# Down and cross-output products in plain fp32 on halves of the array, with the feed-forward sums folded before they are turned

### What does this kernel compute?

```python
c = rmsnorm_2(h, g_cross[l])
m = rmsnorm_2(mem, g_mem[l])
h = h + memory_cross_attention(c, m, w_q_cross[l], w_kv_cross[l], w_o_cross[l])  # ... o @ w_o: (512) -> (1024)

f = rmsnorm_2(h, g_ffn[l])
gt, up = jnp.split(f @ w_gate_up[l], 2, axis=-1)       # 1024 -> 2 x 2816
h = h + (jax.nn.silu(gt) * up) @ w_down[l]             # 2816 -> 1024
return rmsnorm_2(h, g_final)
```

### What does the change do?

The units of w_down and w_o_cross are no longer rounded and split. TensorE reads them raw in `direct_product`, as plain fp32 matmuls with 64 columns of stationary operand, even k-tiles into result partitions 0 to 63 and odd ones into 64 to 127. Their raw slots are free once TensorE has used them, and the ring of six counts only the split units. For a gate-up block ScalarE copies the sum to SBUF; VectorE adds the two partition halves into `folded` (two additions of 64x256), and two fp32 matmuls of 128 columns against a scaled identity turn it. The product of SiLU and up stays in fp32, in three buffers, and its split is gone, as is that of the cross-attention result.

```diff
+HALVES = (slice(0, OWN), OWN_ROWS)
+DIRECT = ('dn', 'oc')
...
-    f_hl = place("f_hl", [P, 2, 2, 2, OWN], X_AT + kb(9), F32R)
+    f_prod = place("f_prod", [P, 3, 2, OWN], X_AT + kb(8.5))
+    folded = place("folded", [P, 2, 256], X_AT + kb(10))
+    ident_rs = place("ident_rs", [P, P], kb(15))
...
-        free.append((slot, ("w_split", u), last_unit))
+        free.append((slot, ("w_used" if u in direct else "w_split", u), last_unit))
...
+        def direct_product(key, lhs, wait, ps=None, first=True, final=True):
...
+            for u, kk in blocks[key]:
+                pe.wait_ge(*done("w_raw", u))
+                raw = raw_view(u).rearrange("p (k n) -> p k n", k=kk)
+                pe.wait_ge(*done(*wait))
+                for j in range(kk):
+                    ins = nc.tensor.matmul(ps[HALVES[j % 2], :], lhs(k), raw[:, j, :], start=(first and k < 2),
+                                           stop=(final and k >= total - 2), skip_group_check=True)
+                    k += 1
...
-            own_product(("oc", b), lambda k: yc_hl[:, k], wait=lambda k: ("yc_split",))
+            direct_product(("oc", b), lambda k: yc[:, k, :], ("yc",))
...
-            turn(("gu", i), [(("gu", i), 512)], by=fold_rs)
+            ps = take(("T", "gu", i))
+            pe.wait_ge(sems["folded"], at("folded", i, 1))
+            for f in range(2):
+                ins = nc.tensor.matmul(ps[:, f * P:(f + 1) * P], folded[:, i % 2, f * P:(f + 1) * P], ident_rs[:, :],
+                                       start=True, stop=True)
...
-                own_product(("dn", i, b), lambda k: f_hl[:, i % 2, k], wait=lambda k: ("f_split", i), ps=sums[b],
-                            first=(i == 0), final=(i == FFN - 1))
+                direct_product(("dn", i, b), lambda k: f_prod[:, i % 3, k, :], ("f_prod", i), ps=sums[b],
+                               first=(i == 0), final=(i == FFN - 1))
...
+            nc.scalar.activation(stage_of(("gu", i)), ps, ACT.Copy).then_inc(sems["staged_act"],
+                act.mark("staged_act", i))
...
-            nc.scalar.activation(f_hl[:, i % 2, :, 0, :], f_prod[:, :, :], ACT.Copy).then_inc(sems["f_hi"],
-                act.mark("f_hi", i))
...
+            for r, (here, other) in enumerate((HALVES, HALVES[::-1])):
+                cols = slice(r * 256, (r + 1) * 256)
+                v.tensor_tensor(folded[here, i % 2, :], ps[here, cols], whole_[other, cols], ALU.add).then_inc(
+                    sems["folded"], dve.mark("folded", i, r, frees=("gu", i)))
...
-            split_lo(("f_split", i), f_hl[:, i % 2, :, 1, :], f_prod[:, :, :], f_hl[:, i % 2, :, 0, :])
```

More of the change, by code:

```diff
@@ L97 @@
     "act_exp", "act_sq", "alpha_exp", "alpha_in", "angles", "attn_bias", "c_copied", "c_hi", "c_norm",
-    "c_split", "const", "cumulated", "decay", "dve_step", "exps", "f_hi", "f_prod", "f_silu",
-    "f_split", "gains", "gate", "gate_in", "gla_intra", "gla_kend", "gla_kinv", "gla_state", "gla_y", "half_squares",
-    "k2_copied", "k_copied", "k_normed", "k_roped", "k_rs", "ke_copied", "km_copied", "ln_den",
+    "c_split", "const", "cumulated", "decay", "dve_step", "exps", "folded", "f_prod", "f_silu",
+    "gains", "gate", "gate_in", "gla_intra", "gla_kend", "gla_kinv", "gla_state", "gla_y", "half_squares", "head_rs",
+    "k2_copied", "k_copied", "k_normed", "k_roped", "ke_copied", "km_copied", "ln_den",
     "load_gains", "load_mem", "load_place_sg_b", "load_small",     "load_x0", "load_x1", "load_x2", "load_x3", "lr_copied", "m_hi", "m_split", "mem_n", "merged", "mg_hi",
@@ L105 @@
     "pc_exp", "pct", "pool_step", "probs", "probs_act", "probs_t", "probs_tv", "psum_ready", "pt2", "q2_copied",
-    "q_copied", "q_normed", "q_roped", "q_rs", "qc_copied", "qkT", "qk_copied", "result", "result_act", "sgu_y", "silu_g",
-    "silu_m", "sincos", "softplus", "staged", "stored", "sv_gelu", "sv_normed", "to_end", "u_gelu", "v2_copied",
+    "q_copied", "q_normed", "q_roped", "qc_copied", "qkT", "qk_copied", "result", "result_act", "sgu_y", "silu_g",
+    "silu_m", "sincos", "softplus", "staged", "staged_act", "stored", "sv_gelu", "sv_normed", "to_end", "u_gelu", "v2_copied",
     "v_copied", "vm_copied", "vmem_copied", "w_hi", "w_split", "w_split_dve", "w_used", "ws_masked",
     "wst_copied", "x", "x_half", "x_hi", "x_rs", "x_split", "x_squares", "xn", "xn_act", "y_hi", "y_split", "ya_hi",
-    "ya_split", "yc_hi", "yc_split", "ys_hi", "ys_split",
+    "ya_split", "yc", "ys_hi", "ys_split",
 ] + [f"w_raw{slot}" for slot in range(RRING + MORE_SLOTS + LATE_SLOTS + LAST_SLOTS + TEMP_SLOTS + OLD_SLOTS + FFN_SLOTS) if
@@ L279, in program @@
     pct = place("pct", [P, 4, P], kb(65))
-    yc_hl = place("yc_hl", [P, CH, 2, OWN], kb(67), F32R)
+    yc = place("yc", [P, CH, OWN], kb(67))
     m_hl = place("m_hl", [P, 2, DK, MEM], A_AT + kb(16), F32R)
@@ L300, in program @@
     f_silu = place("f_silu", [P, 2, OWN], X_AT + kb(8))
-    f_prod = place("f_prod", [P, 2, OWN], X_AT + kb(8.5))
-    f_hl = place("f_hl", [P, 2, 2, 2, OWN], X_AT + kb(9), F32R)
+    f_prod = place("f_prod", [P, 3, 2, OWN], X_AT + kb(8.5))
+    folded = place("folded", [P, 2, 256], X_AT + kb(10))
+    ident_rs = place("ident_rs", [P, P], kb(15))
     w_more = place("w_more", [P, MORE_SLOTS, UNIT], kb(73))
@@ L441, in program, with ring_row, ring_before @@
     n_units = len(units)
+    direct = {u for key, ids in blocks.items() if key[0] in DIRECT for u, _ in ids}
+    split_units = [u for u in range(n_units) if u not in direct]
+    turn_of = {u: i for i, u in enumerate(split_units)}
+    def ring_row(u):
+        return turn_of[u] % HRING
+    def ring_before(u):
+        return split_units[turn_of[u] - HRING] if turn_of[u] >= HRING else None
     def unit_view(ring, u, kk, n):
-        return ring[:, u % HRING, 0:kk * n].rearrange("p (k n) -> p k n", k=kk)
+        return ring[:, ring_row(u), 0:kk * n].rearrange("p (k n) -> p k n", k=kk)
     slots, slot_sem = [], []
@@ L874, in own_product @@
             c.marks[("w_used", u)] = c.marks[("psum_ready",) + key]
+        def direct_product(key, lhs, wait, ps=None, first=True, final=True):
+            if ps is None:
+                ps = take(key)
+            total = sum(kk for _, kk in blocks[key])
+            k = 0
+            for u, kk in blocks[key]:
[6 more added lines that the diff above has]
+                    k += 1
+                done_units[0] += 1
+                if k < total:
+                    ins.then_inc(sems["w_used"], pe.mark("w_used"))
+                    c.marks[("w_used", u)] = c.marks[("w_used",)]
+            ins.then_inc(sems["psum_ready"], ready(key))
+            c.marks[("w_used", u)] = c.marks[("psum_ready",) + key]
         def turn(key, parts, by=fold):
@@ L881, in turn @@
             for part_, n in parts:
-                pe.wait_ge(sems["staged"], at("staged", *part_))
+                pe.wait_ge(*done("staged", *part_))
                 for f in range(n // P):
@@ L1029, in ffn_turn @@
             pe.wait_ge(sems["own_fold"], at("own_fold", "ffn"))
-            turn(("gu", i), [(("gu", i), 512)], by=fold_rs)
+            ps = take(("T", "gu", i))
[3 more added lines that the diff above has]
+                                       start=True, stop=True)
+            ins.then_inc(sems["psum_ready"], ready(("T", "gu", i)))
         def ffn_down(i, halves=range(2)):
             for b in halves:
-                own_product(("dn", i, b), lambda k: f_hl[:, i % 2, k], wait=lambda k: ("f_split", i), ps=sums[b],
-                            first=(i == 0), final=(i == FFN - 1))
+                direct_product(("dn", i, b), lambda k: f_prod[:, i % 3, k, :], ("f_prod", i), ps=sums[b],
+                               first=(i == 0), final=(i == FFN - 1))
                 c.bank[("dn", i, b)] = c.bank[("down", b)]
@@ L1059, in round_until @@
                 u = rounded[0]
+                rounded[0] += 1
+                if u in direct:
+                    continue
                 _, kk, n_, _ = units[u]
                 act.wait_ge(*done("w_raw", u))
-                if u >= HRING:
-                    act.wait_ge(*done("w_used", u - HRING))
-                nc.scalar.activation(w_hi[:, u % HRING, 0:kk * n_], raw_view(u),
+                if ring_before(u) is not None:
+                    act.wait_ge(*done("w_used", ring_before(u)))
+                nc.scalar.activation(w_hi[:, ring_row(u), 0:kk * n_], raw_view(u),
                     ACT.Copy).then_inc(sems["w_hi"], act.mark("w_hi", u))
-                rounded[0] += 1
         def bank_of(*key, look=None):
@@ L1228, in _ @@
                     round_until(blocks[("wog", l, 0)][0][0] + (1 if name == "k" else 3))
-                act.wait_ge(sems[name + "_rs"], at(name + "_rs", l))
+                act.wait_ge(sems["head_rs"], at("head_rs", name, l))
                 for b in range(2):
@@ L1430, in _, with put_on_stage @@
         ps = bank_of("cpv")
```

(67 more changed lines are left out.)

### What did one profiled run look like?

How to read it: one execution, slowest core, us unless ns; L and a number is a source line. 1 busy time by engine, 2 the same in 40 slices (tenths; PEclk the granted TensorE clock), 3 DMA queues, 4 the chain that set the end, 5 groups by cost and what they waited for, 6 DMA issues and landing times.

```text
span 793.0 us, 9880 instructions; the slowest of 8 cores (786.2 to 793.0 us)
## 1 busy us (share of the span) xinstructions
PE 725.3 (91%) x3507; PEld 581.1 (73%) x3507; DVE 516.7 (65%) x974; ACT 426.0 (54%) x751; POOL 130.7 (16%) x85
## 2 busy tenths in 40 slices
PE   4999999979999899999997998979979998699994
PEld 3888787868646799878786844779858886577773
DVE  5995664593365526136459166569898867599997
ACT  4434464675253433346467354366687464478773
POOL 0876232002031055413200220000000000000000
PEclk9999999998999999999998899989989787678887
DMA  8842122122022053203344304766697998799990
GB/s 243 125 143 81 47 74 80 54 81 77 1 48 52 0 146 105 79 30 80 81 103 113 91 1 122 210 208 183 159 301 234 294 285 254 224 270 289 282 280 22
DMA packets 73490, 110.03 MB, mean 139 GB/s; under 512 B 7150, under 2 KB 37858, under 8 KB 73442
## 3 DMA queue, kind: packets, MB, share of 16 engines
q1 hardware_dynamic: 73442, 109.41, 49.9%
HBM read 109.13 MB, written 0.26 MB: 138 GB/s over the span
## 4 chain that ended last, share of the span: by engine, by line
PE 58%; DVE 22%; ACT 10%; issue 7%; DMA 0%; DVEq 0%; ACTq 0%
PE psum L625 37%; DVE w_lo L1472 7%; ACT w_hi L1064 5%; PE psum L865 2%; PE psum L589 2%; PE psum L867 2%; PE psum L759 2%; PE psum L654 2%; PE psum L819 2%; PE psum L656 2%; PE psum L655 2%; PE psum L818 2%; PE psum L765 1%; PE psum L839 1%; DVE stage L2007 1%
## 5 line engine op out<-in xcount | busy, mean ns | idle before, releaser
L2231 POOL TENSOR_TENSOR w_lo<-w_raw,w_hi 128x1024 fp32r<-128x1024 f32 (+3 forms) x43 | 99.6, 2337 | 276.6 <-ACT w_hi L1064 276.6
L625 PE MATMUL psum<-a_hl,w_hi 128*128 128x512 f32 (+2 forms) x480 | 140.7, 380 | 2.8 <-DVE a_hl L1530 2.8
L625 PE MATMUL psum<-w_hi,a_hl 128*128 128x512 f32 (+2 forms) x432 | 134.6, 393 | 2.4 <-DVE a_hl L1530 2.4
L625 PEld LDWEIGHTS psum<-w_hi,a_hl 128*128 128x128 f32 x432 | 94.5, 233 | 13.9 <-POOL w_lo L2231 1.8
L625 PEld LDWEIGHTS psum<-a_hl,w_hi 128*128 128x128 f32 x480 | 89.5, 195 | 18.8 <-DVE a_hl L1530 2.3
L625 PE MATMUL psum<-a_hl,w_lo 128*128 128x512 f32 (+2 forms) x240 | 90.8, 378 | 0.0
L625 PE MATMUL psum<-w_lo,a_hl 128*128 128x512 f32 (+2 forms) x216 | 84.6, 392 | 0.0
L1064 ACT ACTIVATE w_hi<-w_raw 128x1024 fp32r<-128x1024 f32 (+3 forms) x72 | 71.7, 1026 | 15.4 <-DMA w_raw<-in_w_in 9.8
L625 PEld LDWEIGHTS psum<-w_lo,a_hl 128*128 128x128 f32 x216 | 50.3, 233 | 5.1
L625 PEld LDWEIGHTS psum<-a_hl,w_lo 128*128 128x128 f32 x240 | 46.8, 195 | 7.6
L865 PE MATMUL psum<-w_hi,own_hl 128*128 128x512 f32 x96 | 45.3, 472 | 3.4 <-DVE own_hl L1528 1.9
(11 more groups left out here) (353 smaller groups left out, 1522.6 us busy)
## 6 DMA issues: line engine op xcount, KB each, us to landing
w_raw<-in_w_in SPq DMA_DIRECT2D x33, 512.0 KB, 4.9
w_raw<-in_w_out SPq DMA_DIRECT2D x14, 512.0 KB, 4.8
a_raw<-in_w_gate_up SPq DMA_DIRECT2D x26, 256.0 KB, 8.9
w_late<-in_w_gate_up SPq DMA_DIRECT2D x16, 256.0 KB, 8.2
w_late<-in_w_down SPq DMA_DIRECT2D x8, 512.0 KB, 11.9
w_more<-in_w_in SPq DMA_DIRECT2D x7, 512.0 KB, 7.6
w_ffn<-in_w_gate_up SPq DMA_DIRECT2D x14, 256.0 KB, 8.5
w_raw<-in_w_in SPq DMA_DIRECT2D x7, 448.0 KB, 4.7
```

Of the source, the lines that this page charges most:

```text
L625: ins = nc.tensor.matmul(ps, lhs, rhs, start=(first and k == 0 and i == 0), stop=(final and k == total - 1 and i == 2))
L2231: g.tensor_tensor(w_lo[:, u % HRING, 0:kk * n_], raw_view(u), w_hi[:, u % HRING, 0:kk * n_].bitcast(F32), ALU.subtract).then_inc(sems["w_s ...
```

### How fast was the old version?

| what | value |
|---|---|
| time, median of 3 runs (range) | 793.88 us (793.27 to 794.57) |
| profiled execution | 795.06 us, slowest core's span 793.0 us |
| TensorE, VectorE, ScalarE busy | 725.3, 516.7, 426.0 us |
| mean granted clock of the slowest core | 0.923 |
| from 720 to 740 us: TensorE, VectorE, ScalarE busy | 19.76, 19.90, 14.86 us of 20 |
| from 720 to 740 us: granted clock, DMA share, rate | 0.81, 0.98, 293 GB/s |
| the eight matmul records of one turn (L884, at 703.41 us) | 1.17 us |
| last record of a down matmul ends | 782.93 us |

### What was predicted before the run?

VectorE bounds the loop before, TensorE after: some 0.9 us less over nine periods, about 8 us, of which 7 are kept because transfers set a floor of about 784 us; predicted 787 us, range 782 to 793.

### What happened to the run time?

The edit saved 1.0% of the run time.

| | before | with the change |
|---|---|---|
| time, median (range) | 793.62 us (793.27 to 794.57), 4 runs | 784.98 us (784.04 to 787.76), 4 runs |
| ratio to before, 95% interval | | 0.9895 (0.9869 to 0.9921) |
| profiled execution / span of its slowest core | 795.06 / 793.0 us | 784.95 / 783.2 us |
| TensorE, VectorE, ScalarE busy | 725.3, 516.7, 426.0 us | 715.4, 486.1, 404.0 us |

The change is 8.6 us faster.

The account below looks back on a forecast made before the run.

Parts of the forecast that it names:

- VectorE sets the pace before the change: Feed-forward loop: VectorE is busy 19.93 of 20 us, and the chain takes its stage copy every 7.93 us, once per block.
- VectorE would then need some 5.6 us a period: Feed-forward loop: VectorE loses some 3.4 us of work, gains additions of about 0.9 us, and needs some 5.6 us a period.
- Down as four plain fp32 products takes 2.1 to 2.5 us a block: Down product on TensorE: four plain fp32 products of 512 columns, halves running together, take 2.1 to 2.5 us.
- The stated way to a slower kernel: Down product: halves do not run together, four products need 4.2 us, period 8.9 us, time 803 us; chance of slower 0.13.
- The turn: Transposing a gate-up block's sum on TensorE: falls from 1.17 to about 0.5 us.
- TensorE's period is 6.8 to 7.2 us: Feed-forward loop: TensorE becomes the limit at 6.8 to 7.2 us a period, some 0.9 us less over nine periods.
- The transfers end near 772 us and set a floor of about 784 us: Weight transfers, 99% busy: end near 772 us; last down product at about 774 plus a 10 us tail gives about 784.
- Of 8 us I keep 7: Whole kernel: the loop saves about 8 us, the transfers limit that, and 7 us are kept.
- The last down product: End of the feed-forward loop: the last down product can end at about 774 instead of 783 us.
- the tail: Work after the last down product: 10 us, counted in the floor of about 784 us.

### Why was the prediction right?

787 us was forecast, in a range of 782 to 793, and 784.98 was measured. The main cause of the gain is that VectorE, which set the pace of the feed-forward loop with six weight splits for each of eleven blocks, was relieved of the two splits of the down weights. The time from one block to the next, the period, fell from 7.93 us on VectorE to 7.21 us on TensorE (6.24 on cores with the full clock). How far that reaches is set by the weight transfers, which take over as the limit towards the end.

- *VectorE sets the pace before the change.* Right. Cutting 20 of the 22 down loads to half left the kernel before at a ratio of 1.0000 (0.9989 to 1.0011), so it didn't wait for transfers, though they were 99% busy. With the down product put back on split weights and the rest of the change kept, the period is 8.36 us and the kernel slower than before (1.0027, 1.0006 to 1.0048). The forecast that VectorE would then need some 5.6 us a period was a little low, and its own terms give 5.4 (7.93 less 3.4 plus 0.9): VectorE is busy 5.9 us in a period of 7.21. As VectorE is no longer the limit, this costs nothing.
- *Down as four plain fp32 products takes 2.1 to 2.5 us a block, since products on two halves of the array run together.* Right: 2.26 us at a granted clock of 0.81 and 1.87 at 1.00. With neighbours put on the same half it was 3.58 us at 1.00, and the period 7.97 us. The forecast had read this from four short matmuls of the cross attention's scores, which took 1.28 us. The stated way to a slower kernel, halves that don't overlap at 803 us, is what that experiment builds: 791 us with all cores at the high clock, 803 in an execution with half of the cores at the low one.
- *The turn (the matmuls that transpose a block's gate-up sum) falls from 1.17 to 0.5 us, and TensorE's period is 6.8 to 7.2 us.* Right: 0.53 and 7.21 us at a clock of 0.81. With the direct products and the old turn the period was 7.68 us and the kernel took 789.7 us (0.9941, 0.9921 to 0.9960). So the direct products account for about half of the 8.6 us, and the fold for the rest, and only on top of them.
- *The transfers end near 772 us and set a floor of about 784 us.* The mechanism was right. With the change ScalarE waits 8.7 us for gate-up weights on the slowest core, and the chain of work that ended last stands on a transfer from 747 to 758 us. Behind this TensorE stood still for 1.93 us up to 763.40 us, and the next eight matmuls started 0.43 us apart at a granted clock of 0.53, near the lower level of 1.2 GHz, where the four before had 0.23 to 0.24 us at 1.00: the wait costs more than its own length. Halving the down loads took 6 us or more off the cores at the high clock; at the low clock no gain from it is shown. The size was off by 3 us: the transfers ended at about 768.6 us. On the slowest core the loads went on after their stall in the cross attention at 674.0 us, where it was 676.0 before, and the 26.8 MB behind that took some 94.6 us in place of 96.2. Whether the direct cross output made the stall end earlier stays open.
- *Of 8 us I keep 7.* Mis-sized: 8.6 us. The last down product ended at 772.0 us (forecast 774), 10.9 earlier than before; the tail behind it took 11.2 us and not 10. The two errors partly cancel, so it is in part luck that the total came so near.
- *What was missing: the cores part.* One period was forecast, at a clock of 0.81. Before, VectorE's pace hid the clock: from the end of the stall on, the cores at a mean clock of 0.92 to 0.93 took 116.8 to 117.0 us and those at 0.95 to 0.97 took 115.4 to 117.2. With TensorE as the limit, a core at 1.00 has a period of 6.24 us and comes to a transfer 15 us earlier (4.5 of them because its stall ended earlier); from the end of the stall on, the cores at a mean clock of 0.94 took 107.0 to 109.2 us and those at 0.95 to 0.96 took 106.1 to 107.6. The slowest core counts, so TensorE's pace at the low clock still has a share in the time. The shorter turn paid most there: between the slowest core with the old turn and the slowest with the new one, whose loads went on at the same time, it made 2.6 us, on the cores at the high clock about 1 us.

### What carries over to other kernels?

Where one engine is busy throughout and the transfers nearly so, work out the end for the next limit too: the bytes still to come after the last stall, divided by the rate, plus the tail. Here that gave a bound of some 9 us, and 8.6 were measured. Two plain fp32 matmuls with 64 columns of stationary operand each, placed as neighbours on the two halves, can cost TensorE about as much as the two pairs of float32r matmuls that need split weights (2.26 against 2.1 us for a block of down at a clock of 0.81), and leave the splitting engine free; check that neighbours really differ in their half. A side change such as a shorter turn is worth nothing while another engine sets the pace (1.0027 with the splits of down put back), and should be costed after the main one.

### What did the runs show of the hardware?

- Eight records of fp32 matmuls with 64 columns of stationary operand and 512 moving columns took 3.58 us on one half and 1.87 us on alternate halves, both at a granted clock of 1.00.
- Within one execution the granted clock of cores in the same loop was 0.81 for some and 1.00 for others, and it changed inside the loop: on the slowest core with the change it was 0.81 from 720 to 755 us and 0.98 from 755 to 760, with TensorE busy without a gap up to 755 us and in 4.76 of those 5 us; behind a gap of 1.93 us it was 0.53 from 763.40 to 767.00 us. A single period for all eight cores is therefore not to be expected where TensorE is the limit.
